# Input loads into seven buffers issued together, and squares of the norms added down to two chunks on VectorE

## The edit

The ring of input buffers grows from three to seven: the four new ones are float32 views of the columns of hT that belong to tiles 2 and 3. All seven first loads are issued ahead of everything else, and each further one right behind the transposes that free its buffer, up to the seventeenth; the transposes of tiles 2 and 3 go one by one between the eight chunks of tile 0's pooling. The first constants go through the same queue as the loads, ahead of them. In the paired norms a second VectorE addition folds four chunks to two, so that two matmuls with ones are left of four. The build-time model counts additions whose operands are all bfloat16 in SBUF at half the time.

```diff
         def tt(eng, out, in0, in1, op):
+            fast = not any(P._is_psum(a) or a.dtype != BF16 for a in (out, in0, in1))
             return P.add(eng, lambda e: e.tensor_tensor(out, in0, in1, op), reads=[in0, in1], writes=[out],
-                         took=dve_us(many(out)))
+                         took=dve_us(many(out) * (0.5 if fast else 1.0)))
...
-        dma("act", cst[:, 0:128], consts_d[:, 0:128])
+        dma("sp", cst[:, 0:128], consts_d[:, 0:128])
...
-                       stop=(c == (3 if pair else NCH - 1)))
+                       stop=(c == (1 if pair else NCH - 1)))
...
                     lo, hi = hT[:, 0:4, t0:t0 + n], hT[:, 4:8, t0:t0 + n]
                     tt("dve", lo, lo, hi, ALU.add)
+                    lo, hi = hT[:, 0:2, t0:t0 + n], hT[:, 2:4, t0:t0 + n]
+                    tt("dve", lo, lo, hi, ALU.add)
                     return
...
-                ones(range(0, 4) if pair else range(4, 8))
+                ones(range(0, 2) if pair else range(4, 8))
...
-        iobuf = STG + [IF.f(1024)]
+        hT_f = hT.bitcast(F32)
+        assert hT_f.name == hT.name
+        iobuf = ([a.rearrange("p (h n) -> p h n", h=2) for a in STG + [IF.f(1024)]]
+                 + [hT_f[:, 2 * i:2 * i + 2, 512:1024] for i in range(4)])
...
+        def input_steps():
+            order = list(range(NT // 128))
+
+            def load(k):
+                t = order[k]
+                return Step(lambda: dma("sp", iobuf[k % 7], xin[t * 128:(t + 1) * 128, :].rearrange("p (h n) -> p h n", h=2)),
+                            urgent=True)
+
+            def turn(k):
+                t, io = order[k], iobuf[k % 7]
+
+                def s():
                     for half in range(2):
                         pb = banks.get()
                         for cc in range(4):
-                            turn32(pb[:, cc * 128:(cc + 1) * 128], io[:, c * 128:(c + 1) * 128])
+                            turn32(pb[:, cc * 128:(cc + 1) * 128], io[:, half, cc * 128:(cc + 1) * 128])
                         cp("act", xT[:, half * 4:half * 4 + 4, t * 128:(t + 1) * 128],
                            pb[:, :].rearrange("p (c n) -> p c n", c=4))
                         banks.put(pb)
...
+                return Step(s)
+            first = [load(k) for k in range(7)]
+            return first, [[turn(k)] + ([load(k + 7)] if k + 7 < len(order) else []) for k in range(len(order))]
...
-                side[p] += input_steps(0) + p0[:6] + input_steps(1) + p1[:6]
-                more = [s for si in (2, 3) for s in input_steps(si)]
-                per = (len(more) + 7) // 8
+                loads, turns = input_steps()
+                a0, a1 = [[s for k in r for s in turns[k]] for r in (range(0, 4), range(4, 8))]
+                side[p] += loads + a0 + p0[:6] + a1 + p1[:6]
                 for c in range(NCH):
-                    side[p] += p0[6 + c:7 + c] + more[c * per:(c + 1) * per]
-                side[p] += [Step(pump_all, urgent=True)] + p0[14:] + p1[6:]
-                side[p] += input_steps(SAMPLE) + p2[:1] + p2[1:]
+                    side[p] += p0[6 + c:7 + c] + turns[8 + c]
+                side[p] += [Step(pump_all, urgent=True)] + p0[14:] + turns[16] + p1[6:] + p2
```

More of the change, by code:

```diff
@@ L904, in turn @@
                         for cc in range(4):
-                            c = half * 4 + cc
-                            turn32(pb[:, cc * 128:(cc + 1) * 128], io[:, c * 128:(c + 1) * 128])
+                            turn32(pb[:, cc * 128:(cc + 1) * 128], io[:, half, cc * 128:(cc + 1) * 128])
                         cp("act", xT[:, half * 4:half * 4 + 4, t * 128:(t + 1) * 128],
```

## The program it belongs to

```python
def rmsnorm(x, g):
    xf = x.astype(jnp.float32)
    y = xf * lax.rsqrt(jnp.mean(xf * xf, axis=-1, keepdims=True) + EPS)
    return y.astype(x.dtype) * g

def swiglu(h, w1, w3, w2):
    return (jax.nn.silu(h @ w1) * (h @ w3)) @ w2

for i in range(DEPTH):                       # 4
    h = rmsnorm(x, norm_mix[i])
    if i % 2 == 0:                           # trailing means over 2, 4, 8, 16 rows, minus h, times 256x256 blocks
        y, c = pool_mixer(h, pool_ctx[j], pos, pool_w[j], pool_scale[j])
    else:
        y, S = gla_mixer(h, gla_S[j], gla_w_in[j], gla_w_a2[j], gla_b_a[j], gla_norm[j], gla_w_o[j])
    x = x + y
    x = x + swiglu(rmsnorm(x, norm_ffn[i]), ffn_w1[i], ffn_w3[i], ffn_w2[i])
y = rmsnorm(x, norm_final)
```

## The kernel as it stood

| | before |
|---|---|
| time, median of 3 runs | 2776.28 us (2775.35 to 2779.18) |
| profiled execution: time, span of the slowest core | 2777.36 us, 2775.8 us |
| TensorE busy (matmul) | 2702.1 us (97%) |
| VectorE busy | 1609.4 us (58%) |
| ScalarE busy | 1054.6 us (38%) |
| GpSimd busy | 383.3 us (14%) |
| share of the ending chain | TensorE 91%, DMA 4%, VectorE 3%, ScalarE 1% |

### Its profile

How to read it: one execution, slowest core, us unless ns; L and a number is a source line. 1 busy time by engine, 2 the same in 40 slices (tenths; PEclk the granted TensorE clock), 3 DMA queues, 4 the chain that set the end, 5 groups by cost and what they waited for, 6 DMA issues and landing times.

```text
span 2775.8 us, 39413 instructions; the slowest of 8 cores (2756.2 to 2775.8 us)
## 1 busy us (share of the span) xinstructions
PE 2702.1 (97%) x15848; PEld 1389.4 (50%) x15848; DVE 1609.4 (58%) x2767; ACT 1054.6 (38%) x1739; POOL 383.3 (14%) x479
## 2 busy tenths in 40 slices
PE   5989999999999999999999999999998999999998
PEld 3445545445445555444445555555543555555444
DVE  4677266566676667576367325655666666664334
ACT  5333253434554444233223114343454544432112
POOL 1111102121111111021111110112111111010110
PEclk8999999999999999999999999999999999999999
DMA  7385638696657446455645743668766655345663
GB/s 178 55 99 68 82 40 103 107 139 101 119 99 94 63 63 91 62 76 72 81 61 69 96 62 46 86 120 125 104 109 115 84 65 63 48 61 117 78 87 84
DMA packets 408594, 241.00 MB, mean 87 GB/s; under 512 B 44958, under 2 KB 398654, under 8 KB 408380
## 3 DMA queue, kind: packets, MB, share of 16 engines
q0 software_dynamic: 365936, 181.70, 52.7%
q1 hardware_dynamic: 42044, 56.50, 6.4%
q10 hardware_dynamic: 432, 0.29, 0.1%
HBM read 392.20 MB, written 28.83 MB: 152 GB/s over the span
## 4 chain that ended last, share of the span: by engine, by line
PE 91%; DMA 4%; DVE 3%; ACT 1%; issue 0%; SPq 0%; DVEq 0%; POOL 0%; POOLq 0%; ACTq 0%
PE ps L570 90%; DMA ngs<-arena 2%; PE ps L575 1%; DVE hT L607 1%; DMA arena<-xin 1%; DMA fslot<-ffn_w 1%; DMA arena<-sg_in 0%; DVE xT L607 0%; ACT hT L590 0%; ACT arena L590 0%; DVE gb L597 0%; DMA cst<-consts 0%; DVE arena L607 0%; DVE arena L612 0%; DVE fth L607 0%
## 5 line engine op out<-in xcount | busy, mean ns | idle before, releaser
L570 PE MATMUL ps<-hT,fslot 128*128 128x512 bf16 (+1 forms) x7040 | 1355.4, 350 | 28.1 <-DVE hT L607 16.4
L570 PEld LDWEIGHTS ps<-hT,fslot 128*128 128x128 bf16 x7040 | 631.5, 99 | 697.0 <-DVE hT L607 36.4
L570 PE MATMUL ps<-gb,fslot 128*128 128x512 bf16 (+1 forms) x3376 | 645.3, 349 | 7.8 <-DVE gb L597 5.2
L590 ACT ACTIVATE fth<-ps 128x512 f32<-128x512 f32 (+1 forms) x440 | 231.9, 531 | 845.0 <-PE ps L570 808.9
L597 DVE TENSOR_TENSOR gb<-fth,ps 128x512 bf16<-128x512 f32 (+1 forms) x440 | 266.4, 606 | 469.2 <-PE ps L570 429.9
L627 POOL DMA_DIRECT2D fslot<-ffn_w x270 | 234.8, 871 | 1770.5 <-PE ps L570 1719.4
L570 PEld LDWEIGHTS ps<-gb,fslot 128*128 128x128 bf16 x3376 | 302.0, 98 | 322.0 <-DVE gb L597 6.7
L597 DVE TENSOR_TENSOR xT<-ps,xT 128x512 f32<-128x512 f32 (+1 forms) x576 | 325.3, 605 | 117.3 <-PE ps L570 116.5
L590 ACT ACTIVATE arena<-arena 128x256 bf16<-128x256 f32 (+4 forms) x445 | 213.4, 513 | 369.0 <-DVE arena L607 128.5
L590 ACT ACTIVATE arena<-ps 128x512 f32<-128x512 f32 (+7 forms) x383 | 193.2, 529 | 258.9 <-PE ps L570 216.3
L570 PE MATMUL ps<-hT,gslot 128*128 128x512 bf16 (+1 forms) x1440 | 286.0, 348 | 0.2 <-DVE xT L607 0.2
(11 more groups left out here) (62 smaller groups left out, 1214.5 us busy)
## 6 DMA issues: line engine op xcount, KB each, us to landing
fslot<-ffn_w POOLq DMA_DIRECT2D x234, 512.0 KB, 7.4
gslot<-gla_w_in POOLq DMA_DIRECT2D x32, 512.0 KB, 7.7
arena<-sg_in SPq DMA_DIRECT2D x64, 256.0 KB
ngs<-arena SPq DMA_DIRECT2D x64, 256.0 KB
fslot<-ffn_w POOLq DMA_DIRECT2D x36, 384.0 KB, 6.5
arena<-xin SPq DMA_DIRECT2D x17, 512.0 KB
y<-arena SPq DMA_DIRECT2D x17, 512.0 KB
gslot<-gla_w_in POOLq DMA_DIRECT2D x32, 256.0 KB, 6.9
```

The costliest lines, as they stand in the source:

```text
L570: return P.add("pe", lambda e: e.matmul(out, lhsT, rhs, start=start, stop=stop), reads=[lhsT, rhs], writes=[out], took=max(k, 128) / 2400. ...
L590: return P.add("act", lambda e: e.activation(out, in_, func, bias=bias, scale=scale), reads=reads, writes=[out], took=took)
```

## Timing with the edit

Run time went down by 0.81%.

The kernel after takes 2756.2 us (median of four executions: 2753.5, 2753.7, 2758.7 and 2850.3) against 2776.5 us before. In the last of the four one die ran at a lower clock by itself (0.949 to 0.958, against 0.988 to 0.991 in the others), and executions like it are left out of every ratio, median and mean that follows. The ratio is then 0.9919, with a 95% interval of 0.9898 to 0.9940: 22.5 us (0.8%) are gained, 16.7 to 28.3 us by the interval. The mean span of the eight cores, averaged over the executions, falls from 2765.4 us (25 of the kernel before) to 2745.4 us (3), by 20.0 us.

A forecast was written before the change was run, and what follows sets the result against it. The prediction took TensorE to bound the kernel, busy for 2702.1 of 2775.8 us. Its sum was 2776.3 - 8 (start) - 13.1 (matmuls) + 3 (waits and new order), about 2758 us, with a range of 2746 to 2771 us.

The forecast's parts named there:

- a start 8 us shorter: Input path up to the first feed-forward matmul: 8 us gained, which TensorE-bound work behind it passes on to the end.
- The end of the waits for input: Start of the chain: the last wait for a prompt load ends near 44 to 46 us instead of 53.5 us.
- The early chunks: Tile 0's pooling: VectorE's eight chunks start about 5 us earlier, take 21 us in a row and then set the pace.
- Seven buffers as the cause of the start's gain: Input loads, 20 to 30 us: loads wait for one of three buffers at 79 GB/s; seven should keep the queue full.
- 13.1 us of matmuls, nearly all on the path: Paired norms: 68 matmuls go, at a mean of 0.193 us each, 13.1 us, nearly all on the path.
- the additions on VectorE, 20.7 us in sum: Paired norms: 34 additions half as wide, interpolated at 0.68 and 0.28 us, on an engine busy for 58%.
- 3 us for waits and a new order: Where TensorE waits for a norm: 3 us given back for the longer step and the new order of steps.
- The way to the slower side: Start gains nothing, all 34 additions open on the path, 20.7 against 13.1 us: about 2784 us; slower by over 0.2%: 0.05.

## Looking back

### Why the prediction was right, and where its steps were off

The forecast was 2758 us, as a sum of a start 8 us shorter, 13.1 us of matmuls less, and 3 us given back by waits and a new order. Measured: 2756.2 us as the median of all four executions, and a ratio of 0.9919 to the kernel before, 22.5 us less (16.7 to 28.3 us by its interval). The main cause is two gains of about the same size that add up: the input path, 9.4 us when made alone (2767.5 us), and the folded norms together with the corrected build-time durations, 10.8 us when made alone (2763.5 us), 20.2 us together.

**The end of the waits for input: right.** The forecast had the last wait for a prompt load end near 44 to 46 us, not 53.5 us. It ended earlier still: from 17.3 us on the chain waits for no load, and the core's transfers ran at 250 to 274 GB/s from 10 to 40 us where they had dropped to 79. The forecast had taken the 231 GB/s of before for the full rate; it was not. The first feed-forward matmul moved from 64.0 to 57.1 us on the mean of the cores, and with the input path alone the lead of 8.5 us at 158 us was still there at 2684 us, with 8.9 us. TensorE-bound work passes such a lead on, as forecast.

**The early chunks: wrong.** The forecast had VectorE begin the eight chunks of tile 0 about 5 us earlier, and set the pace from there. On core 5 they began at 26.2 us instead of 27.8 us, because the fourth piece of input landed at 17.3 us instead of 19.2 us: with seven loads under way the second and third pieces came later than before. The gain came behind the chunks. They had ended near 49 us before, and the pooling's additions to xT began only at 56.5 us, behind transposes that waited for input; now those begin at 47.1 us, right behind the chunks. VectorE's rows of core 5 before (the first and last operation of the chunks, the additions):

```profile
27.77 0.75 DVE L607 SCALAR_TENSOR_TENSOR arena<-xT,vecs_sb,rstd 128x512 f32<-128x512 f32 x1 [17.35 <-ACT rstd L590]
...
48.58 0.18 DVE L597 TENSOR_TENSOR hT<-arena 128x15 bf16<-128x15 f32 x1
56.48 5.37 DVE L607 SCALAR_TENSOR_TENSOR xT<-ps,vecs_sb,xT 128x512 f32<-128x512 f32 x8 [7.72 <-PE ps L570]
```

and after:

```profile
26.16 0.75 DVE L608 SCALAR_TENSOR_TENSOR arena<-xT,vecs_sb,rstd 128x512 f32<-128x512 f32 x1 [20.61 <-ACT rstd L590]
...
46.96 0.18 DVE L598 TENSOR_TENSOR hT<-arena 128x15 bf16<-128x15 f32 x1
47.05 5.35 DVE L608 SCALAR_TENSOR_TENSOR xT<-ps,vecs_sb,xT 128x512 f32<-128x512 f32 x8
```

So the size of 8 us came out right, but by another road than the chunks' earlier begin.

**Seven buffers as the cause of the start's gain: only in part.** With the whole change but three buffers the first feed-forward matmul was back at 64.8 us, and yet the kernel took 2760.0 us. The order of the input steps and the constants on the load queue bring the sample tile's first feed-forward block from 153.2 to 148.2 us without any further buffer, the buffers bring it to 143.9 us. What of those last 4 us reaches the end is known only roughly: 5.8 us by the ratios, with intervals that overlap, 3.1 us by the mean span of the cores (six executions against three). Which of the order and the constants brings the other part was not tried. The forecast had the right size for the start, but put all of it on the buffers.

**13.1 us of matmuls, nearly all on the path: too much.** With two of the four matmuls left out and nothing added, the kernel took 8.6 us less, not 13. TensorE's busy time did fall by 13.8 us, but 5.4 us came back as idle time on the same core. The forecast's 3 us given back, meant for longer norms and a new order, cover part of that. So the net of 10 us agrees with the 10.8 us measured in part by luck: the additions on VectorE, 20.7 us in sum by the forecast, show no cost of their own in the run that has them, the fewer matmuls and the new durations: it gained 2.2 us more than the run without them, though in another order.

**3 us for waits and a new order: the step that could have turned the forecast.** The forecast did not speak of the line on the duration of bfloat16 additions at all. It is a condition of the gain. With the second addition and two matmuls less, but the old durations, the kernel was 24 us slower than before (ratio 1.0086); with the new durations, 10.8 us faster. The kernels differ in that line alone, which changes nothing but the order:

| | assumed at build for a wide norm's additions | measured | time against before |
|---|---|---|---|
| before | 2.29 us | 1.22 us | |
| second addition, old durations | 3.52 us | 1.91 us | +24 us |
| no second addition, new durations | 1.23 us | 1.22 us | +4 us |
| second addition, new durations | 1.92 us | 1.91 us | -10.8 us |

(Assumed: 0.16 us and 960 columns per us, columns halved in the new durations; measured: 1.217 us for 2048 columns and 0.693 us for 1024.) In the run that was 24 us slower TensorE waited 19.9 us for the additions on one core, up to 7.6 us at once, the longest at a place where before 24 feed-forward matmuls had filled the time, and its idle time on that core was 96.1 us against 71.0 us after the whole change. That an order built on too long an addition uses up the filling work too early is a reading of these rows; no run shows it step by step. It isn't a law that truer durations help: with them alone the kernel was 0.15% slower. The table also fits another reading: the order stays good where the assumed time stays near the 2.29 us of before (1.92 us), and gets worse where it moves away (3.52 and 1.23 us). Against the 1219 rows of TensorE's built order before, the whole change differs in 451 lines, the second addition with the old durations in 1260, the new durations alone in 1671. A greedy order may also jump by chance at a small change. No run here tells these apart. What the table shows is that some 35 us hang on the order in which the same work is done.

**The way to the slower side.** The forecast named all 34 additions open on the path, 2784 us, as the strongest one. Something near it happened in the run with the old durations, and worse, at about 2800 us, by the order and not by the additions' length.

### What to carry to other kernels

When a kernel's order is built from assumed durations, the durations are part of the kernel: price every new operation there, and test a change with and without that line, because the order that follows from it can cost more than the change gives: here two orders of the same work lay some 35 us apart. A lead gained at the start stays to the end of a kernel bound by one engine, but read it off at a later common point and not at the first matmul: here a first matmul 7.6 us later cost 4 us at a block further on, and some 3 to 6 us at the end. Taking work off the bounding engine gives its busy time less what turns into new waiting, here 8.6 of 13 us.

### What the hardware showed

VectorE's additions of bfloat16 in SBUF took 1.217 us for 2048 columns and 0.693 us for 1024, which is, worked out from these two, about half a nanosecond per column and 0.17 us. The Trainium skill, in "VectorE: DVE Perf Modes", section "The perf-mode tier table (the rule you actually need)", gives 1224 ns for such an addition of 2048 elements and 2293 ns for float32. The trace agrees on the first with its 1.217 us; no run here shows a float32 addition of that width, though the old build-time figure, 2.29 us, equals it.

The input path also set how evenly the cores start: with three buffers in the kernel before, the first feed-forward matmul lay between 59.7 and 68.2 us depending on the core, with seven between 56.1 and 58.8 us, and with the new input path alone between 56.4 and 60.2 us (one execution each).

Longer waits came with a lower clock. In the run that was 24 us slower the mean granted clock of TensorE was 0.980 to 0.986 of 2.4 GHz over the cores, against 0.988 to 0.991 after the whole change. The same 15780 matmuls on core 5 were busy for 2698.9 us there and for 2685.5 us after the change: 13 us besides the 25 us of additional idle time. That the waits lowered the clock was not tried by itself.
